# Output projection by seven products on pairs of row tiles, and the token sums moved from GpSimd to VectorE

### What does this kernel compute?

```python
proj = rmsnorm(x, norm_mix) @ w_in             # q, k, v, hyena, gates
a  = diff_attention(...)  @ w_br_attn          # 4 heads, two softmax maps each
hz = long_conv(...)       @ w_br_hyena
g  = sigmoid(gates)                            # gates: 1280 x 2 x 1024
x = x + (g[:, :, 0] * a + g[:, :, 1] * hz) @ w_out     # the output projection
x = x + cross_attention(rmsnorm(x, norm_x), rmsnorm(mem, norm_mem), w_xq, w_xkv, w_xo)
x = x + expert_choice_ffn(rmsnorm(x, norm_ffn), ...)   # 16 experts
y = rmsnorm(x, norm_final)
```

### What was edited?

The output projection works on five pairs of row tiles. In each pair the two tiles are the two halves of the rows, the eight feature blocks are cut into two halves of four, and the columns into two halves of 512; seven products of four matmuls each take the place of four products of eight matmuls. GpSimd makes the sums of weight blocks (`WD1` to `WD4`, 128 x 2048 elements each) once, and four sums of 128 x 512 for each pair, one of them in place in `MT`. ScalarE copies three partial sums of each pair out of PSUM, and VectorE adds them and the PSUM banks to the residual rows, seven passes a pair instead of four. The token sums of the gates are made by VectorE, in 16 passes of 128 x 640 inside the attention loop and behind it. The residual rows are loaded later and pair by pair; buffers lie at other addresses, and the normed rows, the queries and the cross-attention's output overwrite earlier tiles in place.

```diff
-        WO = [at(100, KD, 512), at(176, KD, 512)]
-        X = at(0, NT, D)
-        MEMT, MS = at(40, KD, 2 * NMEM), at(136, 4, D)
-        U2T = at(136, KD, T)
-        XQW, XKW = [at(120 + 8 * b, KD, P) for b in range(2)], [at(124 + 8 * b, KD, P) for b in range(2)]
-        QX, KX = at(60, KD, T), at(100, KD, 2 * NMEM)
-        WXV, VM = [at(176, KD, 512), at(136, KD, 512)], at(120, 4, D)
+        WO = [at(0, KD, 512), at(16, KD, 512)]
+        WD1, WD2, WD4, WD3 = at(32, 4, 512), at(100, 4, 512), at(108, 4, 512), WO[1][:, 0:4, :]
+        ROWS = [[at(176 + 6 * b + 2 * i, 4, P) for i in range(3)] for b in range(2)]
+        WKEPT = [at(188 + 2 * i, 512) for i in range(3)]
+        X = at(120, NT, D)
...
-            sp.dma_start(X[:, 0:NTP, :], a["x_prompt"][0].rearrange("(t p) d -> p t d", p=P)).then_inc(sem["xr_in"], 16)
-            sp.dma_start(X[:, NTP:NT, :], a["x_sample"][0].rearrange("(t p) d -> p t d", p=P)).then_inc(sem["xr_in"], 16)
-            sp.wait_ge(sem["gate_sum"], 3 * GATES)
             sp.dma_start(WO[1], blocked(a["w_out"][0], 512, 512)).then_inc(sem["wo_in"], 16)
             sp.wait_ge(sem["m_ready"], 5 * KD)
+            for i in range(PAIRS):
+                x = a["x_prompt"] if 2 * i < NTP else a["x_sample"]
+                r = 2 * i * P - (0 if 2 * i < NTP else LP)
+                sp.dma_start(X[:, 2 * i:2 * i + 2, :], x[0][r:r + 2 * P, :].rearrange("(t p) d -> p t d", p=P)
+                             ).then_inc(sem[f"x_in_{i}"], 16)
...
-            sums = Count(pool, sem["act_sums"])
-            pool.wait_ge(sem["s_mm"], 2 * NT)
-            half_sum(sums, UD1, U12, U11, ALU.subtract)
-            pool.wait_ge(sem["qk_mm"], 5 * (HEADS - 1))
-            sums.wait()
-            half_sum(sums, UD2, U22, UD1, ALU.subtract)
-            pool.wait_ge(sem["s_mm"], 2 * NT * (HEADS - 1))
-            sums.wait()
-            half_sum(sums, UD4, U21, UD2, ALU.subtract)
-            pool.wait_ge(sem["qk_mm"], 5 * HEADS)
-            sums.wait()
-            half_sum(sums, UD3, U22, U12, ALU.subtract)
...
+            pool.wait_ge(sem["wo_in"], 32)
+            half_sum(mixes, WD1, WO[1][:, 0:4, :], WO[0][:, 0:4, :], ALU.subtract)
+            mixes.wait()
+            half_sum(mixes, WD2, WO[1][:, 4:KD, :], WD1, ALU.subtract)
+            half_sum(mixes, WD3, WO[1][:, 4:KD, :], WO[1][:, 0:4, :], ALU.subtract)
+            mixes.wait()
+            half_sum(mixes, WD4, WO[0][:, 4:KD, :], WD2, ALU.subtract)
+            for i in range(PAIRS):
+                a1, a2, b1, b2 = (MT[:, k:k + 4, tiles[t]] for t in (2 * i, 2 * i + 1) for k in (0, 4))
+                s1, s2, s4 = ROWS[i % 2]
+                pool.wait_ge(sem["m_ready"], 5 * (KD - 1) + i + 1)
+                if i >= 2:
+                    pool.wait_ge(sem["wo_mm"], seven_done(i - 2, G3, PAIRS))
+                half_sum(mixes, s1, b1, b2, ALU.add)
+                mixes.wait()
+                half_sum(mixes, s2, s1, a1, ALU.subtract)
+                half_sum(mixes, b1, a1, b1, ALU.subtract)
+                mixes.wait()
+                half_sum(mixes, s4, a2, s2, ALU.subtract)
...
                 if which == G6:
                     wait("gate_kept", 3 * g + 1)
+                    if g == 0:
+                        wait("act_sums", 16)
...
             wait("exp_ready", 2 * UNITS)
-            wait("act_sums", 4)
...
-            wait("m_ready", 5 * (KD - 1) + 1)
-            wait("wo_in", 32)
-            for q in range(2 * NT):
-                t, n = q // 2, q % 2
-                if n == 0 and t % 2 == 0 and t:
-                    wait("m_ready", 5 * (KD - 1) + t // 2 + 1)
-                if n == 0 and t in (0, 2):
-                    wait("gate_sig", 3 * GATES) if t == 0 else wait("m_ready", 5 * KD)
-                if q >= 6:
-                    wait("x1_ready", q - 5)
-                product(PS[:, q % 6, :], [(MT[:, k, tiles[t]], WO[n][:, k, :]) for k in range(KD)]
-                        ).then_inc(sem["wo_mm"], 1)
-
-                if 1 <= q <= 4:
-                    turn_rows(N_MEM + q - 1)
-                if q in (5, 6):
-                    turn_rows(N_X + q - 5)
-                if q >= 7 and q % 2:
-                    turn_rows(N_X + (q - 3) // 2)
+            def row_product(i, which):
+
+                (a1, a2), (b1, b2) = ([MT[:, k:k + 4, tiles[t]] for k in (0, 4)] for t in (2 * i, 2 * i + 1))
+                s1, s2, s4 = ROWS[i % 2]
+                l, r, bank = {G1: (a1, WO[0][:, 0:4, :], i % 2), G2: (a2, WO[0][:, 4:KD, :], 2), G3: (s4, WO[1][:, 4:KD, :], 3),
+                              G4: (b2, WD4, i % 2), G5: (s1, WD1, 3), G6: (s2, WD2, i % 2), G7: (b1, WD3, i % 2)}[which]
+                if which == G1:
+                    if i == 0:
+                        wait("gate_sig", 3 * GATES)
+                        wait("gate_sum", 3 * GATES)
+                        wait("wo_in", 32)
+                    wait("m_ready", 5 * (KD - 1) + i + 1)
+                    if i >= 2:
+                        wait("x1_ready", x1_done(i - 2, C21))
+                if which == G2 and i:
+                    wait("x1_ready", x1_done(i - 1, C11))
+                if which == G5 and i:
+                    wait("x1_ready", x1_done(i - 1, C12))
+                if which == G6:
+                    wait("pool_sums", 4 * KD + 4 * (i + 2))
+                    wait("wo_kept", 3 * i + 1)
+                if which == G7:
+                    wait("wo_kept", 3 * i + 2)
+                if which == G4:
+                    wait("wo_kept", 3 * i + 3)
+                if which == G3:
+                    wait("x1_ready", x1_done(i, C22))
+                for k in range(4):
+                    last = pe.matmul(PS[:, bank, :], l[:, k, :], r[:, k, :], start=(k == 0 and which in (G1, G2, G5)),
+                                     stop=(k == 3), skip_group_check=which in (G3, G4, G6, G7))
+                last.then_inc(sem["wo_mm"], 1)
+
+            for i in range(PAIRS):
+                row_product(i, G1)
+                if i == 1:
+                    wait("m_ready", 5 * KD)
+                if i == 3:
+                    turn_rows(N_MEM + 1)
+                if i:
+                    row_product(i - 1, G4)
+                    if i == 3:
+                        turn_rows(N_MEM + 2)
+                    row_product(i - 1, G3)
+                    if i == 3:
+                        turn_rows(N_MEM + 3)
+                row_product(i, G2)
+                row_product(i, G6)
+                if i:
+                    turn_rows(n_x(2 * i - 2))
+                row_product(i, G5)
+                if i:
+                    turn_rows(n_x(2 * i - 1))
+                row_product(i, G7)
+                if i == 2:
+                    turn_rows(N_MEM)
+            row_product(PAIRS - 1, G4)
+            row_product(PAIRS - 1, G3)
...
                     if first and b == 0:
-                        wait("x1_ready", min(2 * NT - 1 + n, 2 * NT))
-                        if n == 2:
-                            turn_rows(N_X + NT - 1)
-                            wait("ut_ready", 2 * N_FFN)
-                        else:
-                            wait("ut_ready", 2 * (N_X + 4 * n + 4))
-                    product(PS[:, 4 * b + n, 0:cn], [(XQW[b][:, k, :], U2T[:, k, c0:c0 + cn]) for k in range(KD)]
+                        wait("x1_ready", (x1_done(PAIRS - 1, C22), x1_done(PAIRS - 1, C21), x1_done(PAIRS - 1, C12))[n])
+                        wait("ut_ready", 2 * (n_x((3, 7, 9)[n]) + 1))
+                    product(PS[:, cross_bank(b, n), 0:cn], [(XQW[b][:, k, :], U2T[:, k, c0:c0 + cn]) for k in range(KD)]
                             ).then_inc(sem["xb_mm"], 1)
+                    if first and b == 0 and n < 2:
+                        turn_rows(n_x(NTP + n))
                 product(PS[:, 4 * b + 3, :], [(XKW[b][:, k, :], MEMT[:, k, :]) for k in range(KD)]).then_inc(sem["xb_mm"], 1)
 
             cross_project(0, 0, True)
...
+            def row_kept(i, n, which):
+
+                act.wait_ge(sem["wo_mm"], seven_done(i, which, PAIRS))
+                if i:
+                    act.wait_ge(sem["x1_ready"], x1_done(i - 1, (C11, C12, C22)[n]))
+                act.copy(WKEPT[n], PS[:, i % 2, :]).then_inc(sem["wo_kept"], 1)
...
+            acts = Count(dve, sem["act_sums"])
+
+            def act_sum(n):
+
+                kind, k = n // 4, n % 4
+                u11, u12, u21, u22 = UT[:, k, 0:HT2], UT[:, k, HT2:T], UT[:, 4 + k, 0:HT2], UT[:, 4 + k, HT2:T]
+                out, l, r = ((UD1[:, k, :], u12, u11), (UD2[:, k, :], u22, UD1[:, k, :]),
+                             (UD4[:, k, :], u21, UD2[:, k, :]), (UD3[:, k, :], u22, u12))[kind]
+                if n:
+                    acts.wait()
+                if n == 4:
+                    dve.wait_ge(sem["qk_mm"], 5 * (HEADS - 1))
+                if n == 12:
+                    dve.wait_ge(sem["qk_mm"], 5 * HEADS)
```

(170 more changed lines are left out.)

### What does the profiler show before the change?

How to read it: one execution, slowest core, us unless ns; L and a number is a source line. 1 busy time by engine, 2 the same in 40 slices (tenths; PEclk the granted TensorE clock), 3 DMA queues, 4 the chain that set the end, 5 groups by cost and what they waited for, 6 DMA issues and landing times.

```text
span 2802.7 us, 29841 instructions
## 1 busy us (share of the span) xinstructions
PE 2670.5 (95%) x12450; PEld 1794.6 (64%) x12450; DVE 836.9 (30%) x1448; ACT 403.5 (14%) x920; POOL 203.3 (7%) x232
## 2 busy tenths in 40 slices
PE   7999899999989999999999999969999999999994
PEld 4554454465657777754455495537887887888783
DVE  5556642276772212132100042271111111111112
ACT  3120000244451110111000031010000000000002
POOL 0220100000110010000000000001100100100100
PEclk9999999999999999999999999979999999999997
DMA  4110211000010111230111001137877877787774
GB/s 152 31 49 38 58 45 30 1 16 1 1 46 23 40 28 32 87 122 0 45 45 30 30 31 75 60 113 277 269 251 255 262 273 258 234 278 251 241 255 160
DMA packets 189603, 315.00 MB, mean 112 GB/s; under 512 B 5979, under 2 KB 69808, under 8 KB 188881
## 3 DMA queue, kind: packets, MB, share of 16 engines
q1 hardware_dynamic: 181712, 292.74, 30.4%
q0 software_dynamic: 7808, 21.11, 3.1%
HBM read 287.61 MB, written 26.21 MB: 112 GB/s over the span
## 4 chain that ended last, share of the span: by engine, by line
PE 89%; DVE 7%; ACT 1%; issue 1%; DMA 1%; SPq 0%; POOL 0%; DVEq 0%; ACTq 0%; POOLq 0%
PE banks L659 69%; PE banks L939 9%; PE banks L840 5%; PE banks L860 2%; PE banks L1199 2%; DVE arena L1636 2%; PE banks L875 1%; PE banks L675 1%; DVE att L1736 1%; PE banks L1168 1%; DVE arena L1493 0%; DVE arena L1922 0%; DVE arena L1755 0%; DVE arena L1925 0%; ACT arena L1454 0%
## 5 line engine op out<-in xcount | busy, mean ns | idle before, releaser
L659 PE MATMUL banks<-arena 128*128 128x160 f32 (+3 forms) x8708 | 2035.5, 395 | 23.3 <-ACT arena L1258 7.9
L659 PEld LDWEIGHTS banks<-arena 128*128 128x128 f32 x8708 | 1367.2, 191 | 676.5 <-issue 620.1
L939 PE MATMUL banks<-arena 128*128 128x320 f32 x896 | 243.4, 432 | 0.5 <-ACT arena L1361 0.5
L939 PEld LDWEIGHTS banks<-arena 128*128 128x128 f32 x896 | 169.7, 190 | 70.2 <-ACT arena L1361 1.0
L1992 DVE TENSOR_TENSOR arena<-arena,banks 128x160 f32<-128x160 f32 x128 | 41.1, 321 | 522.4 <-ACT arena L1443 522.4
L1443 ACT ACTIVATE arena<-banks 128x160 f32<-128x160 f32 x128 | 38.9, 304 | 825.8 <-PE banks L659 825.8
L840 PE MATMUL banks<-arena 128*128 128x512 f32 (+1 forms) x384 | 144.0, 525 | 2.5 <-DVE arena L1676 2.5
L1736 DVE TENSOR_REDUCE att<-banks 128x1 f32<-128x1024 f32 (+1 forms) x80 | 81.3, 1058 | 128.7 <-PE banks L860 128.6
L579 POOL TENSOR_TENSOR arena<-arena 128x512 f32<-128x512 f32 (+1 forms) x36 | 62.7, 1751 | 739.6 <-PE banks L860 335.0
L840 PEld LDWEIGHTS banks<-arena 128*128 128x128 f32 x384 | 71.2, 192 | 56.2 <-issue 53.3
L1320 ACT ACTIVATE arena<-banks,att 128x1024 f32<-128x1024 f32 (+1 forms) x80 | 78.8, 986 | 129.2 <-DVE att L1736 129.0
(11 more groups left out here) (202 smaller groups left out, 1298.0 us busy)
## 6 DMA issues: line engine op xcount, KB each, us to landing
arena<-in_w_exp_gate SPq DMA_DIRECT2D x32, 2048.0 KB, 7.9
arena<-in_w_exp_up SPq DMA_DIRECT2D x32, 2048.0 KB, 12.8
arena<-in_w_exp_down SPq DMA_DIRECT2D x32, 2048.0 KB, 18.1
arena<-in_w_in SPq DMA_DIRECT2D x36, 512.0 KB, 4.3
residual_rows<-arena SPq DMA_DIRECT2D x10, 512.0 KB, 2.6
normed_rows<-arena SPq DMA_DIRECT2D x10, 512.0 KB, 2.6
arena<-residual_rows SPq DMA_DIRECT2D x5, 1024.0 KB, 9.0
out<-arena SPq DMA_DIRECT2D x10, 512.0 KB, 6.5
```

What stands on the lines that cost most here:

```text
L659: last = pe.matmul(out, l, r, start=(n == 0), stop=(n == len(pairs) - 1))
L939: last = pe.matmul(PS[:, 3 * (g % 2) + bank, 0:GN], l[:, k, :], r[:, k, :], start=(k == 0 and which in (G1, G2, G5)), stop=(k == 3), skip_ ...
```

### How fast was the old version?

| | before |
|---|---|
| median of 3 runs (lowest to highest) | 2807.63 us (2804.64 to 2811.07) |
| the profiled execution's own time | 2804.52 us |
| its span in the trace | 2802.7 us |
| PE busy in the span | 2670.5 us (95%) |
| DVE (VectorE) busy | 836.9 us (30%) |
| ACT (ScalarE) busy | 403.5 us (14%) |
| POOL (GpSimd) busy | 203.3 us (7%) |
| granted TensorE clock, mean | 0.981 |
| chain that ended last, share of PE | 89% |
| chain that ended last, share of DVE | 7% |

### What was expected?

TensorE was taken to set the time in the output projection: 2807.6 - 17.2 (products) + 3 (merge delays) + 1.5 (last pair's copies), attention's effects cancelling, gave about 2795 us, range 2786 to 2805 us.

### What happened to the run time?

Faster: a run takes 0.96% less time than it did.

| | before | after |
|---|---|---|
| median (lowest to highest), 4 runs each | 2806.14 us (2804.4 to 2811.07) | 2779.76 us (2778.26 to 2781.62) |
| the profiled execution's own time | 2804.52 us | 2778.26 us |
| its span | 2802.7 us | 2776.5 us |
| PE busy | 2670.5 us | 2649.8 us |
| DVE busy | 836.9 us | 857.4 us |

The ratio of after to before is 0.9904, with a 95% interval of 0.9886 to 0.9921: about 26 us less, where 12.7 us less were forecast.

A forecast was written before the change was run, and what follows sets the result against it.

The forecast's parts named there:

- the seven products take an eighth off a path that TensorE sets, 17.2 us: Output projection: seven half-length products for eight cut TensorE's 137.4 us of products by an eighth, 17.2 us off the path.
- GpSimd's weight sums delay the merge of the last branches, charged with 3 us: Last branches: GpSimd's four weight sums, estimated 18 us, run while VectorE merges; 3 us charged for delays.
- the feared 8 us of lateness: Slower case, output projection: GpSimd, slowed by VectorE, delivers the first pair's sums 8 us late; chance of a slower kernel 0.04.
- the last pair's hand-over costs 1.5 us: End of output projection: the last pair has no next pair to cover its copies, 1 to 2 us more, summed as 1.5.
- in attention the two effects cancel: Attention: 3 us credited for the collision that goes away against perhaps 3 us for new VectorE passes in later units.
- one collision of a GpSimd sum with VectorE's softmax pass: Attention, 685.8 us: a VectorE pass that started with a GpSimd sum was about 5 us late; 3 us credited for removal.
- 3 us of new VectorE work: Attention's later units, where the chain runs through VectorE: the new passes, about 0.8 us each, may cost 3 us.
- The mean of 1.65 us: Attention: mean length of the VectorE pass, against which the 6.68 us pass at 685.8 us was judged late.
- the passes beside projections were hidden, as forecast: Attention: those of the 16 new VectorE passes that run beside projections should hide behind TensorE, about 0.8 us each.

### Why was the prediction wrong in size and right in direction?

**The main cause.** The kernel got 26 us faster from two gains: 15.0 us in the stage of the output projection, where seven products take the place of eight, and 10.4 us in attention, where two GpSimd sums of 5.58 us each no longer hold up a VectorE softmax pass that TensorE waits for. With the token sums alone moved, the kernel took 0.9965 of the time before (attention's stage 8.7 us less); with the projection alone changed, 0.9962 (the projection's stage 15.0 us less); with both, 0.9904. That it was the length of GpSimd's instructions is shown by the kernel before with its four sums cut into passes of a quarter: the softmax pass that took 6.67 us took 2.63 us, TensorE's wait of 4.24 us became 0.20 us, and the kernel took 0.9959 of the time. The forecast of 2795 us added up a fall of 12.7 us, and the stages show 26.3: 10.4 us of the difference lie in attention, 2.3 in the projection's stage, and 1.0 behind it stays open.

**Right: the seven products take an eighth off a path that TensorE sets, 17.2 us.** From the projection's start to the third chunk of cross-attention's projection it took 148.3 us instead of 166.1, 17.8 us less. TensorE's waits in that stretch were 0.68 us for a copy and 1.03 us at its end, against 1.59 and 0.94 us before, so 0.8 of the 17.8 us come from shorter waits and 17.0 from the products.

**Right: GpSimd's weight sums delay the merge of the last branches, charged with 3 us.** The two last branches took 37.4 us instead of 34.5, and the merge passes beside GpSimd's weight sums up to 4.02 us instead of 0.42. With the weight sums cut into quarters the branches took 34.5 us again in the one trace of it, and the stage 183.0 us instead of 185.8. TensorE did not wait for GpSimd's sums in either, so the feared 8 us of lateness there did not come.

**Wrong by about 2 us: the last pair's hand-over costs 1.5 us.** The last pair of row tiles waited 0.68 us for its copy, but a wait of 1.59 us ahead of cross-attention went away: in the changed kernel the first chunk of the next product starts at 1335.41 us without a wait, and the last row sum is taken beside it, from 1335.61 us.

**Wrong, and the step that failed: in attention the two effects cancel.** The prediction saw one collision of a GpSimd sum with VectorE's softmax pass, at 685.8 us, worth 5 us, credited 3 of them, and set 3 us of new VectorE work against them. Three things were mis-sized. First, there were two such collisions. The chain of the kernel before shows the second long pass, at 768.0 us, as 2.59 us of VectorE and 4.01 us of "issue", while VectorE's own timeline has it whole, with 6.67 us. TensorE's waits for the pass from 525 to 865 us (us in total, times, longest) say the same. From the chain in order of time, and from the waits:

```profile
768.00 2.59 DVE arena L1755
770.58 4.01 issue
...
PE banks L875 <- DVE arena L1755: 8.7, 3, 4.2
```

The mean of 1.65 us that served as the pass's ordinary length already held both: over 32 passes it is 11.3 us more than the 1.30 us after the change. Second, a wait cost more than its length: behind both the granted clock was 0.66 in a stretch of 10 us, where it is 1.00 after the change, and the kernel before fell 6.6 us further behind the changed one at the first wait of 4.24 us. 0.66 is a mean of the two levels, 1.2 and 2.4 GHz: turns of 1.04 us took 1.97 us there. Third, VectorE's new passes in the later units, charged with 3 us, cost little: the kernel before lagged 13.0 us at 785.69 and 12.4 us at 803.50 us, while the changed one ran four of them. The two behind the loop cost 2.1 us; the passes beside projections were hidden, as forecast (the lag was 6.5 us at 699 and at 762 us). So the term was a gain of 10.4 us, not zero.

The Trainium skill ("SBUF — State Buffer", section "Who interferes with whom") says that a VectorE instruction with two inputs in SBUF contends with a GpSimd instruction that reads SBUF, and it calls the pair of ports that the two share an exclusive lock. The traces agree: the softmax pass and the merge's second pass, both with two SBUF inputs, took 6.67 and 4.02 us beside GpSimd sums of 128 x 2560 and 128 x 2048, and the merge's first pass, with one input in PSUM, kept its 0.67 to 0.69 us among the same sums.

The Trainium skill ("TensorE: Matmul & The Clock Gate", section "What's actually happening") says that the throttled clock is the idle state and that activity releases it. The rows agree in that the granted clock fell behind each wait of 4.24 us and was back later; they do not show what the chip looks at.

### What carries over to other kernels?

Where GpSimd works beside VectorE, look at the longest single GpSimd instruction, not at GpSimd's busy time: a sum of 5.58 us, released by TensorE's own progress, began within 0.01 us of the same softmax pass in both traced kernels that had it whole, and cutting it into quarters gave back 10.7 us of a loss of about 12.5 without moving it to another engine (0.9959 of the time). Size a wait of TensorE by how far the trace lags behind it, not by its own length, and read a suspicious pass in its engine's timeline, since the chain can split it into two names. An arithmetic saving on a path that the matmuls set came out as counted, so the terms around it deserve the time of the forecast.

### What did the runs show of the hardware that had not been expected?

The same instructions at the start of attention, which no kernel here changed, ran at two speeds. Behind a wait of 3.65 us that all of them have, the scores took 1.99 us with the whole change and 3.79 us with the token sums alone moved. PE's timelines, the whole change first:

```profile
535.12 1.99 PE L893 MATMUL banks<-arena 64*128 64x512 f32 x8 [3.65 <-ACT arena L1390]
```

```profile
538.51 3.79 PE L846 MATMUL banks<-arena 64*128 64x512 f32 x8 [3.65 <-ACT arena L1307]
```

The granted clock from 525 to 600 us was 1.00 in one and 0.95 in the other; of six profiled executions three had the one and three the other. What decides it no run here shows. Over the six profiled executions the mark at unit 9 lies between 606.5 and 612.8 us, so a single execution of this kernel says little about a change of 5 us. The projection's stage agreed within 0.1 us wherever its code was the same: 200.8 us in three kernels with eight products, 185.8 us in two with seven.
